# The weight split ahead of the eviction in VectorE's order of a two-block transformer kernel

## The diff under test

In each step of the flow VectorE splits piece q + 4 before it evicts piece q and does the mixer's work of the step, instead of after. What is left of piece q - 1 still comes first.

```diff
@@ -3133,8 +3133,8 @@
                 if job.first + q:
                     last, at = self.job(job.first + q - 1)
                     last.vector_late(dve, at)
+                self.split_low(dve, job.first + q + FLOW - 1)
                 job.vector(dve, q)
-                self.split_low(dve, job.first + q + FLOW - 1)
         job.vector_late(dve, job.pieces - 1)
```

## The computation

```
for l in range(2):
    x = x + 0.5 * swiglu_ffn(rms_norm_2(x, ffn1_norm[l]), ...)     # 1024 -> 2816 -> 1024
    h = rms_norm_2(x, mix_norm[l])
    rq, rk, rv, rg, c_q, c_kv, k_rope = split(h @ w_in[l])
    y_ret = retention(rq, rk, rv, rg, ...)                         # 4 heads of 128, chunks of 128
    y_mla = mla_attention(c_q, c_kv, k_rope, ...)                  # 8 heads, causal, QK-norm
    x = x + concatenate([y_ret, y_mla]) @ w_o[l]
    x = x + 0.5 * swiglu_ffn(rms_norm_2(x, ffn2_norm[l]), ...)
```

## The kernel as it stood

| what | value |
|---|---|
| time, median of 3 runs | 4190.28 us (4189.07 to 4190.74) |
| profiled execution: time, span | 4189.07 us, 4187.3 us |
| busy PE / DVE / ACT / POOL | 3443.0 / 2388.4 / 1318.4 / 1622.2 us |
| low splits on DVE (L3110) x344 | 394.6 us busy, 1156 ns each |
| high splits on ACT (L3103) x344 | 340.3 us busy, 991 ns each |
| second block, 3100 to 3300 us: PE busy, DVE busy | 198.71 us, 123.73 us |
| second block, 3500 to 3700 us: PE busy, DVE busy | 199.74 us, 119.40 us |

### Profiler output for the unedited kernel

How to read it: one execution, slowest core, us unless ns; L and a number is a source line. 1 busy time by engine, 2 the same in 40 slices (tenths; PEclk the granted TensorE clock), 3 DMA queues, 4 the chain that set the end, 5 groups by cost and what they waited for, 6 DMA issues and landing times. The chain is left out here.

```text
span 4187.3 us, 45229 instructions
## 1 busy us (share of the span) xinstructions
PE 3443.0 (82%) x15428; PEld 2245.6 (54%) x15428; DVE 2388.4 (57%) x5179; ACT 1318.4 (31%) x2756; POOL 1622.2 (39%) x1695
## 2 busy tenths in 40 slices
PE   7988888888766677777888676766789989999899
PEld 4856633333322232222676432322359979999799
DVE  3265656666556566654365665565655565555565
ACT  3264311112111111111364221111134454444553
POOL 0010466666666666666030466666620020000300
PEclk9999999999998888889999888988989999999999
DMA  5222499999999999999233799999954424445154
GB/s 200 94 87 91 176 368 398 401 396 409 376 363 361 354 355 357 361 353 365 93 134 131 295 363 359 364 350 378 363 217 176 164 91 182 175 180 187 64 194 145
DMA packets 246386, 1096.00 MB, mean 262 GB/s; under 512 B 27280, under 2 KB 30608, under 8 KB 227344
## 3 DMA queue, kind: packets, MB, share of 16 engines
q0 software_dynamic: 221184, 805.40, 49.7%
q1 hardware_dynamic: 24976, 287.73, 18.6%
HBM read 1091.97 MB, written 1.05 MB: 261 GB/s over the span
## 5 line engine op out<-in xcount | busy, mean ns | idle before, releaser
L2021 PE MATMUL ps<-v_rows,diagonal 128*128 128x512 f32 x3072 | 1538.4, 654 | 572.1 <-issue 215.4
L2021 PEld LDWEIGHTS ps<-v_rows,diagonal 128*128 128x128 f32 x3072 | 617.5, 209 | 1466.6 <-issue 1130.3
L1883 DVE CUSTOM_DVE_ANT_0 u_rows<-u_rows,ps 128x1024 f32<-128x1024 f32 x768 | 923.5, 1220 | 743.0 <-DMA u_rows<-in_u,experts 469.0
L1855 POOL DMA_INDIRECT v_rows<-in_v,experts x768 | 728.4, 948 | 513.8 <-issue 214.7
L1845 POOL DMA_INDIRECT u_rows<-in_u,experts x768 | 733.2, 955 | 366.1 <-issue 228.7
L1934 ACT ACTIVATE hidden<-hidden 128x2 f32<-128x2 f32 x384 | 77.6, 203 | 1756.4 <-DVEq L1885 880.4
L2741 PE MATMUL ps<-h_high,weights_high 128*128 128x256 f32 x1664 | 482.5, 290 | 16.1 <-DVE h_low L2617 13.3
L2741 PE MATMUL ps<-h_low,weights_high 128*128 128x256 f32 x1664 | 475.3, 286 | 0.0
L2741 PE MATMUL ps<-h_high,weights_low 128*128 128x256 f32 x1664 | 475.1, 285 | 0.0
L3110 DVE TENSOR_TENSOR weights_low<-ring,weights_high 128x1024 fp32r<-128x1024 f32 (+2 forms) x344 | 394.6, 1156 | 63.8 <-ACT weights_high L3103 61.9
L3103 ACT ACTIVATE weights_high<-ring 128x1024 fp32r<-128x1024 f32 (+2 forms) x344 | 340.3, 991 | 183.3 <-PE ps L2741 125.1
(11 more groups left out here) (349 smaller groups left out, 4327.5 us busy)
## 6 DMA issues: line engine op xcount, KB each, us to landing
ring<-in_ffn_gu SPq DMA_DIRECT2D x44, 2048.0 KB
ring<-in_w_in SPq DMA_DIRECT2D x26, 2048.0 KB
ring<-in_w_mod SPq DMA_DIRECT2D x24, 2048.0 KB
ring<-in_ffn_down SPq DMA_DIRECT2D x32, 1408.0 KB
ring<-in_peer_wq SPq DMA_DIRECT2D x8, 2048.0 KB
u_rows<-in_u,experts POOLq DMA_INDIRECT x768
v_rows<-in_v,experts POOLq DMA_INDIRECT x768
ring<-in_w_out SPq DMA_DIRECT2D x4, 2048.0 KB
```

What stands on the lines that cost most here:

```text
L1855: pool.indirect_dma_start(self.VROWS[n % self.v_slots][:, :], None, m.dram["v"], bass.IndirectOffsetOnAxis(ap=self.IDX[:, n:n + 1], axis=0 ...
L1883: dve.tensor_tensor_reduce(rows[:, :], rows[:, :], self.rows(), 1.0, 0.0, ALU.mult, ALU.add, self.HID[:, t % 2, s + r:s + r + 1])
L2021: mm = pe.matmul(self.A.ps[:, self.Y_BANK + half, :], self.DIAG[:, (g % DIAGONALS) * GROUP + r, :], rows[:, half * 512:(half + 1) * 512], ...
```

## Measured

The edit cost 0.57% of the run time.

| what | before | after |
|---|---|---|
| time, median | 4189.67 us | 4215.38 us |
| after / before | | 1.0057 (95% interval 1.0044 to 1.0069) |
| profiled execution: span | 4187.3 us | 4193.2 us |
| first product of the second block to the last | 3099.3 to 4183.9: 1084.6 us | 3079.7 to 4189.9: 1110.2 us |

The kernel is slower: by the ratio about 24 us, by the two medians 25.7 us.

A forecast was written before the change was run, and what follows sets the result against it. The prediction took TensorE as full in the feed-forward stretches, with slack only in the two mixers. Two mixers at +1.5 us less 2 us at job boundaries gave +1 us on 4190.28: 4191.3 us, range 4185.5 to 4197.5.

The forecast's parts named there:

- TensorE is full there and every split pieces ahead: Feed-forward stretches of the second block: TensorE has no slack and splits are ready early, so an earlier split buys nothing.
- the blocked eviction in the mixers: Each mixer: an eviction freeing a PSUM bank stands behind a split waiting for its transfer; TensorE waits 4.5 us.
- its offset: Each mixer: the split releasing the third projection tile starts about 3.3 us earlier, taken as about -3.2 us.
- The gain of 3.2 us for each mixer: Each mixer: earlier split, slot release and next transfer, for which ScalarE idles 13.03 us, save about 3.2 us.
- The sentence that TensorE waits behind ScalarE's evictions there: Mixer, around the third projection tile: ScalarE's idling for the transfer was said to hold up TensorE; about 3.2 us each.
- the net of 4.5 - 3.2: Each mixer: wait minus gain gives +1.3 us, about +1.5 us with later small delays.
- The gain at the job boundaries: Job boundaries: the split leaves the path to the operand's last low half; 2 us saved of 13.3 us of waits.

## Looking back

### Why the prediction was wrong

The prediction forecast no change that matters (4191.3 us). The kernel took 4215.38 us, slower by a ratio of 1.0057 (1.0044 to 1.0069). The second block grew by 25.6 us, and two causes explain it.

**Main cause, missed altogether: in the feed-forward stretches the new order makes ScalarE and VectorE take turns.** The four stretches took 788.5 us against 772.0 before, 16.5 of the 25.6 us. The prediction said that TensorE is full there and every split pieces ahead, so that the order of VectorE cannot matter. It looked only at what TensorE waits for, and not at how long ScalarE and VectorE need for a piece when each waits for the other. ScalarE does its late work on piece q - 1 (the activation of the gate, or the high half of a hidden value) once VectorE has evicted it, and then the high split of piece q + 4. With the change VectorE must do the low split of piece q + 4 before it may evict piece q. The four follow one another. From start to start it is 0.45 us from the eviction to the activation, 0.33 to the high split, 1.07 to the low split and 1.15 to the next eviction: 3.00 us from one eviction to the next, and 3.28 where a tile ends; the mean over a gate-and-up job is 3.06 to 3.08 us. TensorE needs 2.88 us for a piece. Before, the low split filled the time in which VectorE waited for TensorE.

The lag is (3.06 - 2.88) x 44 = about 8 us in a job of 44 pieces. The four PSUM banks that the pieces go through hide most of it: gate-and-up itself grows only by 515.8 - 511.0 = 4.8 us in four jobs. The rest comes due at the job's end, where the down projection needs the last low half of the hidden values: TensorE waits 1.88 to 1.90 us, four times (7.6 us), and behind two of the four waits the granted clock falls for a while (0.63 over the next 4 us). The four down stretches grow by 272.7 - 261.0 = 11.7 us; what is left of it beyond the waits and the two falls, some 1.5 us, wasn't separated.

With the new order in the gate-and-up jobs alone, the second block took 14.6 us more than before, and the time rose by a ratio of 1.0038. With the whole change but ScalarE splitting ahead of its late work there, the feed-forward stretches fell from 788.5 to 770.9 us, though VectorE's splits and so the release of the slots were still early. So it is the chain, and neither the transfers nor the place of the split on VectorE by itself.

**Second cause: the blocked eviction in the mixers, foreseen, but its offset did not exist.** The prediction put 4.5 us of waiting on TensorE where the evictions that free two PSUM banks come to stand behind a split that waits for a tile. Measured: 4.18 and 4.33 us. It left out what follows a wait: the granted clock fell to 0.61 over the next 3 us, and four product records took 3.59 us instead of the 1.88 us of the four ahead of the wait. Together this step costs 6.2 us in each mixer. With that one step put back and all else changed, the second block was 12.2 us shorter than with the whole change.

**The gain of 3.2 us for each mixer did not come.** The prediction took the earlier release of a ring slot as TensorE's gain, since ScalarE idles 13.03 us for the tile. The release came 3.2 us earlier, counted by TensorE's rows, and ScalarE's wait fell to 10.18 us, but TensorE had not been waiting: in the kernel before, its rows there follow one another with no idle time. Nor did the shift reach the next transfer, the one that the blocked eviction waits for. That transfer goes into a slot from which TensorE reads the mixer's own weights, and it is TensorE that releases the slot, when its products from it are done. Timelines before,

```profile
3324.66 3.61 PE L2287 MATMUL ps<-latents,ring 128*128 128x256 f32 x16
...
3343.62 1.88 PE L2300 MATMUL ps<-ring,latents 128*128 128x512 f32 x4
...
3345.57 0.33 SPq L193 DMA_DIRECT2D ring<-in_w_in  x1
```

and after:

```profile
3328.77 1.88 PE L2300 MATMUL ps<-ring,latents 128*128 128x512 f32 x4
...
3330.73 0.33 SPq L193 DMA_DIRECT2D ring<-in_w_in  x1
```

The transfer was issued 0.07 us after the end of these products before, and 0.08 us after it with the change. From the row of 3324.66 to the first product of the group whose later ones wait for the blocked eviction (3350.16), TensorE took 25.51 us before and 25.53 us after. So the wait of about 4.5 us came out partly by luck: the prediction took 3.2 us off both the eviction and the product that waits for it, and neither moved, so the error cancelled in their difference. The sentence that TensorE waits behind ScalarE's evictions there had no row of TensorE behind it, and the net of 4.5 - 3.2 should have been +6.2.

**The gain at the job boundaries was right in sign, too small, and had another mechanism.** It was put at 2 us, for the wait for the operand's last low half. With both causes put back, the second block was 4.0 us shorter than before, and the time fell by a ratio of 0.9988 (0.9978 to 0.9998). But that wait did not shrink: it totals 13.9 us against 13.3 with the whole change, and 14.4 us with both causes put back. What went was a gap of 2.21 us ahead of the job behind the first out projection: with the new order the slot is free earlier, the next tile's transfer starts 2.9 us earlier, and ScalarE's split of it no longer waits 3.09 us for the transfer. This is the gain by earlier release that the prediction looked for in the mixer; it came where TensorE itself stood behind the transfer. The ends of the two out projections hold 2.8 of the 4.0 us; the rest wasn't separated.

Sum, in the order in which the kernels differ by one step each: -4.0 (everything but the two causes) + 17.4 (the new order in gate-and-up on top of it: 1098.0 - 1080.6) + 12.2 (the mixer step) = +25.6 us. Alone, on the kernel before, the order in gate-and-up cost 14.6 us. The 2.8 us between 17.4 and 14.6 lie in the mixers, which this order leaves alone: the second mixer took 155.8 us with the mixer step put back and 153.1 us with both put back. The clock has a part in it. Behind the same wait of 3.5 us in the second mixer, over 3926 to 3930 us in both traces, the granted clock was 0.50 in the first and 1.00 in the second, with the same instructions in the same order. How much of the 2.8 us the clock makes up wasn't separated.

The Trainium skill, page "PSUM — Partial Sum Buffer", section "Engine vs sequencer instructions", says that the queues of ScalarE, VectorE and GpSimd are strictly first in, first out. Both causes are of that kind, and the trace agrees: in the mixer, evictions whose input, products of 3330.76 to 3332.74, had been there for 8 us ran only at 3340.66, behind the split of 3339.52.

### What to carry to other kernels

An operation that is off the critical path is not free to move: ask what it will wait for in its new place, and what then stands behind it in the same queue. Follow the loop from an eviction through the other engine and back to the next eviction, sum it, and compare it with the time of a piece on the bounding engine; buffers between them hide a loop that is a few per cent too long only until the next stage needs the last result. And ending a wait of another engine is worth something only where the bounding engine's own rows show idle time: the same earlier release of a ring slot gave nothing in the mixer and about 2 us behind the first out projection, where TensorE stood idle for the tile.

### What the runs showed of the hardware

A short wait of TensorE can cost more than itself. Windows of the kernel after, around the wait of 1.88 us that ended at 3224.76:

```profile
3218.00:3222.00 4.00, 4.00 (x36) 4.00 (x35) 1.78 (x4) 2.31 (x4) 0.00 (x0) 1.00 0.20 42
3222.00:3226.00 4.00, 2.12 (x17) 1.91 (x16) 2.76 (x4) 2.30 (x4) 0.00 (x0) 0.95 0.79 318
3226.00:3230.00 4.00, 4.00 (x24) 4.00 (x24) 3.31 (x5) 1.30 (x2) 0.00 (x0) 0.63 0.42 131
3230.00:3234.00 4.00, 4.00 (x36) 4.00 (x36) 2.58 (x3) 2.97 (x5) 0.00 (x0) 1.00 0.58 234
...
3583.00:3587.00 4.00, 4.00 (x36) 4.00 (x35) 3.56 (x5) 1.43 (x3) 0.00 (x0) 1.00 0.37 91
```

The granted clock was 1.00 (2.4 GHz), then 0.63 over 4 us after the wait, and 24 products ran in them instead of 36; at 4.00 / 36 us for a product the 12 missing ones are, as an estimate, 1.3 us, on top of 1.88. It does not come behind every such wait. Of the four in this kernel, the one that ended at 3777.10 was followed by 0.63 over 3779 to 3783 as well, but behind the one that ended at 3582.01 (last row), and behind that of 4134.45, the clock stayed at 1.00. The Trainium skill, page "TensorE: Matmul & The Clock Gate", section "What's actually happening", has it that the throttled state is the default and activity releases it; the rows agree, since the clock is back at 1.00 in the next window with TensorE busy all the time.
